# Attention in plain fp32 tile pairs, and modulation tiles turned by transposes, in a two-layer diffusion block

## The chip, the cores and the metric

The kernel runs on one core of a Trainium2 chip. The metric is the device time of one execution in microseconds (us). Five engines work side by side and meet through semaphores: TensorE (PE in the profile; its weight loads are PEld), VectorE (DVE), ScalarE (ACT), GpSimd (POOL) and SyncE (SP), which issues the transfers here. PE multiplies a stationary tile of up to 128 x 128 with a moving stream of columns and accumulates in eight PSUM banks of 128 x 512 fp32 numbers.

## The reference

A block of two transformer layers works on 256 latent tokens `x` and 256 context tokens `ctx`, width 1024. Each layer has its own modulation vectors, made from a condition vector `c` for the latents and `c_ctx` for the context:

```
mod_l = (silu(c)     @ ada_w[i] + ada_b[i])      # 6 x 1024
mod_c = (silu(c_ctx) @ ada_w[i] + ada_b[i])
h = rmsnorm(x) * (1 + scale) + shift             # scale, shift from mod
x = x + gate * attention(h)
x = x + gate * channel_mixer(norm and modulate again)
```

Layer 0 attends with 16 latent heads: queries and keys of 64 + 32 numbers, values of 64, built for each head from low-rank vectors. Latents see all 512 tokens, context tokens see the 256 context tokens. Its channel mixer is a dense SwiGLU. Layer 1 has 16 query heads of 64 on 4 key and value heads; latents see a window of 128 and the context, with a sink logit for each head in the softmax. Context tokens are no longer updated there. Its mixer is a mixture of eight SwiGLU experts, two per token. The output is the normed latent stream, in fp32.

## The kernel before

*Numbers.* Most matrix products are made of three streams at full rate: each fp32 operand is split into a rounded high part and a remainder (`_hi`, `_lo`, type fp32r), and `three` sums hi x hi, hi x lo and lo x hi. ScalarE makes the high parts with copies, VectorE the remainders with subtractions. A plain fp32 operand goes through PE too, but in two passes and more slowly.

*Stages.* Eight modulation tiles, layer-0 projections, layer-0 attention in pairs of heads, output projection, dense mixer, layer-1 projections, layer-1 attention in four quarters (one for each key head, with four query heads), output projection, experts. The first two of these stages and the two attentions are what the change touches.

*Modulation tiles.* A tile is 256 columns of `ada_w`. `ada_mms` makes it with 16 plain fp32 passes (8 chunks of the contraction, two vectors): chunk `kc` goes into PE's column tile `kc % 4`, 32 columns wide, so a bank's four groups of 32 partitions hold partial sums in their first two rows. ScalarE copies the bank to SBUF (`ada_rows`, `first_rows`), and `ada_turn` turns these rows into columns and adds the four partial sums in one product with a small 0/1 matrix `pair_sum`. ScalarE copies the resulting four numbers per partition to `mod_in` (`ada_cols_to`, L639). The first eight tiles (loop over `ADA_FIRST`) use two banks in turn: tile `a` waits for the columns of tile `a - 2`. The other tiles are spread over the attentions, one to every second unit: a unit with even number makes a tile (`ada_half`, which waits for the columns of the tile before), the unit after turns it.

*Layer-0 attention.* The loop over `M_UNITS` has six units for each pair of heads: latent queries 0 to 127, latent queries 128 to 255, and the context queries, for either head. For unit `u` PE turns the normalised probabilities with four transposes (`mla_turn`), issues the scores of unit `u + 2`, then a projection of the next pair (no projection in steps 2 and 4), then a modulation tile or its turn. Every third unit starts with the value product of the head before (`mla_pv`): 18 passes with all 128 value columns of the pair, of which ScalarE and VectorE use the 64 rows of that head (`mla_o_hi`, `mla_o_lo`). Around it, in the order of each engine's own list: VectorE takes the remainder of the turned tile (`mla_p_lo`), the maximum of the scores (`mla_max`), then projection work, the reciprocal (`mla_rsum`) and weight remainders (`mla_w_lo`); ScalarE takes the high part of the turned tile (`mla_p_hi`), the modulation copy, the exponentials (`mla_exp`); POOL multiplies by the reciprocal.

*Layer-1 attention.* The loop over `G_UNITS` has 32 units: head `u // 2`, query half `u % 2`. The order is the same: turn, scores of unit `u + 2` (`g_scores`: three streams of 512 keys and a product that adds the mask), part of the next quarter's query projection in steps 0 to 3, the rotation of those queries in step 4, modulation tile or turn. Keys stand twice (`k_hi`, `k_lo`), so that a head's queries meet a copy on their own partitions. Every second unit starts with a value product of 12 passes (`g_pv`). VectorE's order is remainder of the turned tile, maximum, sum and reciprocal, and in step 5 the rotary step of the next queries (`q_rope`, `q_low`), in steps 6 and 7 of the first two quarters a weight remainder (`qw_low`).

*Transfers.* SP issues all loads on one queue, in a fixed order; no list of it is part of the change. The first eight tiles' weights are loaded at L457.

Of the kernel before, what the change touches and what calls it, by code (L numbers as in the profile page):

```python
# [136 lines left out]
def build(nc, x_in, cols_in, ada_w, moe_w, mla_w, w_dq, w_dkv, w_o0, w_qkv, sinks, w_o1,  # L137
# [5 lines left out]
    with stack:  # L143
# [40 lines left out]
        pair_sum = place("pair_sum", [P, 2])  # L184
# [14 lines left out]
        sq_ring_at = cursor[0]  # L199
# [16 lines left out]
        mq_lo = place("mq_lo", [QKD, 2, T], f32r)  # L216
        assert cursor[0] <= w_hi0 + 2 * SLOT * 4
        mw_hi = place("mw_hi", [P, MW_COLS], f32r, at=w_hi0 + 2 * SLOT * 4)
        cursor[0] = w_lo0
        mv_hi = place("mv_hi", [P, 4, P], f32r)  # L220
        mv_lo = place("mv_lo", [P, 4, P], f32r)
        pl_hi = place("pl_hi", [P, 4, TL], f32r)
        pl_lo = place("pl_lo", [P, 4, TL], f32r)
# [4 lines left out]
        cursor[0] = ring0 + SLOTS * SLOT * 4  # L228
        gp = place("gp", [P, 3, T])
        gt_hi = place("gt_hi", [P, 4, TL], f32r)  # L230
        gt_lo = place("gt_lo", [P, 4, TL], f32r)
        assert cursor[0] <= ring0 + (SLOTS + 2) * SLOT * 4
        cursor[0] = ring0 + 2 * SLOTS * SLOT * 4
        gq_hi = place("gq_hi", [P, 2, 2, TL], f32r)
        gq_lo = place("gq_lo", [P, 2, 2, TL], f32r)
        assert cursor[0] <= ring0 + (2 * SLOTS + 1) * SLOT * 4, cursor[0]
        cursor[0] = sq_ring_at
        gq = place("gq", [P, 2, TL])
        g_rot = place("g_rot", [P, 2, TL])

# [13 lines left out]
        pc_hi = place("pc_hi", [P, 2, TL], f32r)  # L254
        pc_lo = place("pc_lo", [P, 2, TL], f32r)
# [15 lines left out]
        k_hi = place("k_hi", [P, 4, T], f32r)  # L271
        k_lo = place("k_lo", [P, 4, T], f32r)
        v_hi = place("v_hi", [P, 4, 256], f32r)
        v_lo = place("v_lo", [P, 4, 256], f32r)
# [51 lines left out]
        ADA_ROWS, ADA_TURNED = B[7][:, 0:ADA_W], B[7][:, ADA_W:ADA_W + 4]  # L326
        FIRST_BANKS = (B[7], B[0])
# [12 lines left out]
        s_pair = sem("pair_sum_set")  # L340
# [20 lines left out]
        def normed(key, step, n):  # L361
# [11 lines left out]
        m = {s: sem(f"mla_{s}") for s in ("w_hi", "w_lo", "proj", "q_f32", "k_hi", "k_lo", "v_hi", "v_lo", "rope",  # L373
                                          "q_hi", "q_lo", "scores", "max", "exp", "rsum", "normed",
                                          "turned", "p_hi", "p_lo", "pv", "o_hi", "o_lo")}
# [6 lines left out]
        s_kdup_hi = sem("k1_hi")  # L382
        s_kdup_lo = sem("k1_lo")
        s_kdup2 = sem("k1_copied")
        s_v1hi = sem("v1_hi")
        s_v1lo = sem("v1_lo")
        qw_full, qw_hi, qw_lo = sem("qw_full"), sem("qw_hi"), sem("qw_lo")
        g = {s: sem(f"gqa_{s}") for s in ("proj", "q_f32", "rot", "rope", "q_hi", "q_lo", "scores",
                                          "max", "nmax", "exp", "esink", "sum", "rsum", "normed", "turned",
                                          "p_hi", "p_lo", "pv", "o_hi", "o_lo")}  # L390
# [29 lines left out]
        G_T, G_PV, G_Q, G_ROT = (2, 3), 4, 5, 6  # L420
# [208 lines left out]
        def _(act):  # L629
# [8 lines left out]
            def ada_cols_to(layer, m0, turned=ADA_TURNED):  # L638
                act.copy(mod_in[layer][:, bass.ds(m0, 2), :], turned.rearrange("p (m v) -> p m v", v=2))\  # L639
                    .then_inc(ad["cols"], 1)  # L640

            def ada_first_rows(n):
                act.wait_ge(ada_first_mm, n + 1)
                act.copy(first_rows[n % 2][:, :], FIRST_BANKS[n % 2][:, 0:ADA_W]).then_inc(ad["rows"], 1)
# [8 lines left out]

            def ada_tile_cols(n, layer, m0):
                act.wait_ge(ad["turned"], n + (ADA_FIRST + 1))
                ada_cols_to(layer, m0)
# [49 lines left out]
            for n in range(ADA_FIRST):  # L706
                ada_first_rows(n)
                ada_first_cols(n)
# [25 lines left out]
            def mla_p_hi(u):  # L734
                act.wait_ge(m["turned"], u + 1)
                if u >= 3:
                    act.wait_ge(m["pv"], u // 3)
                turned, t = B[M_T[u % 2]], u % 3
                if t < 2:
                    act.copy(pl_hi[:, :, t * P:(t + 1) * P],  # L740
                             turned[:, :].rearrange("p (c q) -> p c q", c=4)).then_inc(m["p_hi"], 1)
                else:
                    act.copy(pc_hi[:, :, :], turned[:, :].rearrange("p (c q) -> p c q", c=2)).then_inc(m["p_hi"], 1)

            def mla_o_hi(h):
                act.wait_ge(m["pv"], h + 1)
                rows = slice(HD * (h % 2), HD * (h % 2 + 1))
                act.copy(h_hi[rows, h // 2, :], B[M_PV][rows, :]).then_inc(m["o_hi"], 1)
# [26 lines left out]
            def mla_v_hi(n):  # L775
                act.wait_ge(m["proj"], nth(n, 3))
                if n:
                    act.wait_ge(m["pv"], 2 * n)
                act.copy(mv_hi[:, :, :], B[M_KV][:, :].rearrange("p (t n) -> p t n", t=4)).then_inc(m["v_hi"], 1)

            def mla_ada_cols(k):
# [38 lines left out]
            for u in range(M_UNITS):  # L820
                n, step = divmod(u, 6)
                if step in (0, 3) and u:
                    mla_o_hi(u // 3 - 1)
# [1537 lines left out]
```

## Time and profile before

| | |
|---|---|
| median of 3 runs | 1531.35 us (1529.29 to 1539.78) |
| the profiled execution | 1545.28 us |
| its span in the trace | 1543.1 us |
| PE busy | 1424.0 us (92%), 8299 matmuls |
| PEld busy | 1197.1 us (78%) |
| VectorE busy | 851.1 us (55%) |
| ScalarE busy | 699.0 us (45%) |
| GpSimd busy | 171.1 us (11%) |
| mean granted clock of PE | 0.946 |

The profile is of one execution. Busy time is what an engine spent in instructions; an engine can be busy and yet not set the end. PE's matmuls are pipelined, so durations of neighbours overlap, and the distance from one start to the next is the better measure of their cost. "Idle before" with a releaser says how long an engine had stood idle and what let it go on. The granted clock is the share of PE's full speed that the chip allowed in a stretch.

### The profile page before, as it was taken

How to read it: one execution, taken by the hardware profiler on the slowest of the kernel's cores; microseconds unless marked ns; L12 is line 12 of the kernel's file. 1: busy time of each engine (PE TensorE's matmuls, PEld its weight loads, DVE VectorE, ACT ScalarE, POOL GpSimd, SP SyncE). 2: the span in 40 equal slices, each digit the busy share in tenths (PEclk: the TensorE clock that was granted, in tenths of full speed). 3: DMA queues.
4: the chain of work that ended last, by engine and by line, in shares of the span. 5: the costliest groups of instructions: out<-in, count | busy, mean ns of one | idle time of the engine just before them, and what ended most of it. 6: DMA issues, size and time to landing. Idle time of an engine off the chain costs nothing.

```text
span 1543.1 us, 22502 instructions
## 1 busy us (share of the span) xinstructions
PE 1424.0 (92%) x8299; PEld 1197.1 (78%) x8300; DVE 851.1 (55%) x1204; ACT 699.0 (45%) x1086; POOL 171.1 (11%) x145
## 2 busy tenths in 40 slices
PE   7889999897999999999889987888999999999987
PEld 3667878675888888888676666888998898898886
DVE  0557777544333242333655554357787887886443
ACT  2446565533221121212454444456676676666342
POOL 0012222200321312122012220000000000000000
PEclk9989999998999999999999889679999999999997
DMA  9303433541333243322024336239798889888340
GB/s 360 138 28 135 144 134 125 178 137 48 109 82 90 65 133 108 84 79 99 30 80 137 110 110 201 86 136 322 272 321 310 311 300 327 302 308 306 111 147 29
DMA packets 119671, 252.01 MB, mean 163 GB/s; under 512 B 7968, under 2 KB 81952, under 8 KB 118560
## 3 DMA queue, kind: packets, MB, share of 16 engines
q1 hardware_dynamic: 119584, 250.81, 48.0%
q8 instruction: 60, 0.98, 0.3%
q14 instruction: 27, 0.22, 0.0%
HBM read 249.74 MB, written 1.05 MB: 163 GB/s over the span
## 4 chain that ended last, share of the span: by engine, by line
PE 64%; DVE 14%; DMA 10%; ACT 6%; issue 5%; SPq 0%; ACTq 0%; POOL 0%; DVEq 0%; POOLq 0%
PE bank L1654 62%; DMA m_raw<-in_moe 8%; DVE m_lo L1510 4%; ACT m_hi L1020 2%; DVE pl_lo L1223 1%; DVE sq L1153 1%; DMA ada_raw<-in_ada 1%; PE bank L2010 1%; DMA first_w<-in_ada 1%; DVE nmax L1208 1%; DVE h_lo L1232 1%; DVE mw_lo L1237 1%; PE bank L2086 1%; DVE h_lo L1146 1%; ACT gt_hi L929 0%
## 5 line engine op out<-in xcount | busy, mean ns | idle before, releaser
L1510 DVE TENSOR_TENSOR m_lo<-m_raw,m_hi 128x1536 fp32r<-128x1536 f32 (+1 forms) x192 | 309.8, 1621 | 116.1 <-ACT m_hi L1020 114.3
L1020 ACT CAST m_hi<-m_raw 128x1536 fp32r<-128x1536 f32 (+1 forms) x192 | 263.2, 1374 | 152.0 <-DMA m_raw<-in_moe 80.1
L1654 PE MATMUL bank<-h_hi,w_hi 128*128 128x512 f32 (+1 forms) x544 | 213.3, 392 | 11.1 <-DVE h_lo L1146 11.1
L1654 PE MATMUL bank<-h_lo,w_hi 128*128 128x512 f32 (+1 forms) x544 | 210.1, 386 | 0.0
L1654 PE MATMUL bank<-h_hi,w_lo 128*128 128x512 f32 (+2 forms) x544 | 206.5, 387 | 0.0
L1654 PE MATMUL bank<-m_hi,xg_hi 128*128 128x384 f32 (+1 forms) x448 | 149.9, 335 | 4.5 <-DVE m_lo L1510 4.0
L1654 PE MATMUL bank<-m_lo,xg_hi 128*128 128x384 f32 (+1 forms) x448 | 146.6, 327 | 0.0
L1654 PE MATMUL bank<-m_hi,xg_lo 128*128 128x384 f32 (+1 forms) x448 | 146.5, 327 | 0.0
L1127 DVE TENSOR_TENSOR w_lo<-raw,w_hi 128x2048 fp32r<-128x2048 f32 (+4 forms) x49 | 112.7, 2304 | 50.6 <-ACT w_hi L877 33.4
L1654 PEld LDWEIGHTS bank<-h_hi,w_hi 128*128 128x128 f32 x544 | 103.6, 190 | 38.4 <-issue 11.7
L1654 PEld LDWEIGHTS bank<-h_lo,w_hi 128*128 128x128 f32 x544 | 103.8, 191 | 23.3 <-issue 0.7
L1654 PEld LDWEIGHTS bank<-h_hi,w_lo 128*128 128x128 f32 (+1 forms) x544 | 102.9, 189 | 22.3
L896 ACT ACTIVATE sil<-bank 128x512 f32<-128x512 f32 x22 | 13.2, 598 | 189.9 <-PE bank L1654 189.9
L1375 DVE TENSOR_TENSOR hid<-bank,sil 128x512 f32<-128x512 f32 x22 | 15.2, 692 | 150.0 <-ACT sil L896 150.0
L877 ACT CAST w_hi<-raw 128x2048 fp32r<-128x2048 f32 (+3 forms) x34 | 59.7, 1755 | 79.9 <-PE bank L1654 79.9
L1654 PEld LDWEIGHTS bank<-m_hi,xg_hi 128*128 128x128 f32 x448 | 86.4, 193 | 7.7 <-issue 4.9
L1654 PE MATMUL bank<-m_hi,sh_hi 128*128 128x512 f32 x198 | 80.0, 404 | 11.2 <-DVE m_lo L1510 10.2
L1654 PEld LDWEIGHTS bank<-m_lo,xg_hi 128*128 128x128 f32 x448 | 86.6, 193 | 0.2
L1341 DVE SCALAR_TENSOR_TENSOR x_t<-bank,mod,x_t 128x256 f32<-128x256 f32 x88 | 37.2, 478 | 89.4 <-PE bank L1654 89.4
L1654 PEld LDWEIGHTS bank<-m_hi,xg_lo 128*128 128x128 f32 x448 | 86.4, 193 | 0.0
L1654 PE MATMUL bank<-m_hi,sh_lo 128*128 128x512 f32 x198 | 78.6, 397 | 0.0
L1654 PE MATMUL bank<-m_lo,sh_hi 128*128 128x512 f32 x198 | 78.4, 396 | 0.0
(281 smaller groups left out, 2935.1 us busy)
## 6 DMA issues: line engine op xcount, KB each, us to landing
m_raw<-in_moe SPq DMA_DIRECT2D x144, 768.0 KB, 5.7
ada_raw<-in_ada SPq DMA_DIRECT2D x80, 512.0 KB, 4.5
m_raw<-in_moe SPq DMA_DIRECT2D x48, 512.0 KB, 3.8
raw<-in_ffn_w_gate_up SPq DMA_DIRECT2D x44, 512.0 KB, 4.9
first_w<-in_ada SPq DMA_DIRECT2D x8, 1024.0 KB, 15.9
mw_raw<-in_mla SPq DMA_DIRECT2D x8, 640.0 KB, 7.0
raw<-in_ffn_w_down SPq DMA_DIRECT2D x8, 576.0 KB, 4.5
raw<-in_ffn_w_down SPq DMA_DIRECT2D x12, 384.0 KB, 3.2
```

Source lines behind the costliest of these rows:

```text
L877: act.copy(w_hi[:, slot, 0:item_size(ITEMS[s % NITEMS])], raw[:, slot, 0:item_size(ITEMS[s % NITEMS])]).then_inc(split_hi, 1)
L1020: act.copy(m_hi[:, slot, 0:size], m_raw[:, slot, 0:size]).then_inc(mo["w_hi"], 1)
L1127: dve.tensor_tensor(w_lo[:, slot, 0:size], raw[:, slot, 0:size], w_hi[:, slot, 0:size].bitcast(f32), ALU.subtract).then_inc(split_lo, 1)
L1146: dve.scalar_tensor_tensor(out=dst_lo[:, kc, cs], in0=sq[:, home + kc, cs], scalar=shift(kc, v), in1=dst_hi[:, kc, cs].bitcast(f32), op0=A ...
L1153: dve.scalar_tensor_tensor(out=sq[:, home + kc, cs], in0=src(kc, cs), scalar=gains(kc, v), in1=bank[:, cs], op0=ALU.mult, op1=ALU.mult).th ...
L1208: dve.tensor_reduce(nmax[:, t, 0:1], B[u % 2][:, :], AX.X, ALU.max, negate=True).then_inc(m["max"], 1)
L1223: dve.tensor_tensor(pl_lo[:, :, cs], turned[:, :].rearrange("p (c q) -> p c q", c=4), pl_hi[:, :, cs].bitcast(f32), ALU.subtract).then_inc ...
L1232: dve.tensor_tensor(h_lo[rows, h // 2, :], B[M_PV][rows, :], h_hi[rows, h // 2, :].bitcast(f32), ALU.subtract).then_inc(m["o_lo"], 1)
L1237: dve.tensor_tensor(mw(mw_lo, part), mw(mw_raw[:, n % MW_RING], part), mw(mw_hi, part).bitcast(f32), ALU.subtract).then_inc(m["w_lo"], 1)
L1341: last = dve.scalar_tensor_tensor(out=x_t[:, mc, HALVES[v]], in0=bank[:, HALVES[v]], scalar=mod[layer][:, 8 * which + mc, v:v + 1], in1=x_ ...
L1510: dve.tensor_tensor(m_lo[:, slot, 0:cut], m_raw[:, slot, 0:cut], m_hi[:, slot, 0:cut].bitcast(f32), ALU.subtract).then_inc(mo["w_lo"], 1)
L1654: return pe.matmul(out_, lhs, rhs, start=start, stop=stop, skip_group_check=True)
```

## The change

1. *Modulation turn.* `ada_turn` turns the copied rows with two transposes instead of the product with `pair_sum`, which goes, with its set-up. The turned tile is 256 columns wide, and VectorE adds the partial sums and picks the rows in one reduction (`ada_cols`), which takes the place of ScalarE's copy. The first eight tiles use four banks instead of two. In the attention loops `ada_cols` stands behind the maximum of unit `u + 2` in VectorE's list; in layer 0 in even units, in layer 1 in odd ones.
2. *Value products.* Probabilities and values stay plain fp32 (`pl`, `pc`, `mv`; `gt`, `v1`), with one copy of each on ScalarE and no remainders. The new `two_heads` makes the product of two heads, alternating: head `j` goes into the column tile of 64 columns that starts at `64 * j`, with its own values only. A product is made once for each pair of heads, in layer 0 once in six units, in layer 1 once in four; the copies `o_hi` and `o_lo` take all 128 rows at once. Probabilities have two buffers, one per head.
3. *Layer-1 scores.* Queries and keys stay plain fp32 (`gq`, `kd`), with no high part and no remainder. `g_scores` runs once in two units and makes the scores of two heads: head `j` on the row tile of 64 rows that starts at `64 * j`, alternating, into two of four banks. Units now go through the two heads of a pair first (`head(u)`), so a pair of units is the same query half of two heads. Only one bank is left for turns, and the query rotation shares it.
4. *Order in layer 1.* VectorE's `q_rope` moves ahead of the maximum in step 5. The output weights of layer 1 keep the reference's order of rows.

The core of the diff:

```diff
-        FIRST_BANKS = (B[7], B[0])
+        FIRST_BANKS = (B[7], B[0], B[1], B[2])
-        G_T, G_PV, G_Q, G_ROT = (2, 3), 4, 5, 6
+        G_S, G_T, G_PV, G_Q = (0, 1, 3, 6), 2, 4, 5
+        def head(u):
+            return 2 * (u // 4) + u % 2
...
             def ada_first_rows(n):
                 act.wait_ge(ada_first_mm, n + 1)
+                if n >= 2:
+                    act.wait_ge(ad["turned"], n - 1)
...
-            def ada_first_cols(n):
-                act.wait_ge(ad["turned"], n + 1)
-                ada_cols_to(0, 2 * n, FIRST_BANKS[n % 2][:, ADA_W:ADA_W + 4])
+            def ada_cols(n, layer, m0, turned=ADA_TURNED):
+                dve.wait_ge(ad["turned"], n + 1)
+                dve.tensor_reduce(mod_in[layer][:, m0:m0 + 2, :],
+                                  turned.rearrange("p (m j r) -> p m r j", m=2, j=4)[:, :, 0:2, :], AX.X, ALU.add)\
+                   .then_inc(ad["cols"], 1)
...
                 for j in range(2):
-                    last = mm(turned[:, 2 * j:2 * j + 2], rows[:, j * P:(j + 1) * P],
-                              pair_sum[:, :], True, True)
+                    last = pe.transpose(turned[:, j * P:(j + 1) * P], rows[:, j * P:(j + 1) * P], ident[:, :])
...
-            pe.wait_ge(s_pair, 5)
             for a in range(ADA_FIRST):
                 pe.wait_ge(first_full[a], 16)
-                if a >= 2:
-                    pe.wait_ge(ad["cols"], a - 1)
+                if a >= 4:
+                    pe.wait_ge(ad["cols"], a - 3)
...
+            def two_heads(bank, cs, v_of, p_of, blocks):
+                for b in range(blocks):
+                    for j in range(2):
+                        last = mm(bank[HD * j:HD * (j + 1), cs], v_of(b, j), p_of(b, j), b == 0, b == blocks - 1)
+                return last
+
+            def mla_pv(n):
+                pe.wait_ge(m["p"], 6 * n + 6)
+                pe.wait_ge(m["v"], n + 1)
+                if n:
+                    pe.wait_ge(m["o_lo"], n)
+                two_heads(B[M_PV], LAT, lambda b, j: mv[:, b, HD * j:HD * (j + 1)], lambda b, j: pl[:, j, b, :], 4)
+                two_heads(B[M_PV], CTX, lambda b, j: mv[:, 2 + b, HD * j:HD * (j + 1)],
+                          lambda b, j: pc[:, j, b, :], 2).then_inc(m["pv"], 1)
...
(VectorE's list in layer 0)
-                if step in (0, 3) and u:
-                    mla_o_lo(u // 3 - 1)
-                mla_p_lo(u)
+                if step == 0 and u:
+                    mla_o_lo(n - 1)
                 if u + 2 < M_UNITS:
                     mla_max(u + 2)
+                if u % 2 == 0 and u:
+                    mla_ada_cols(u // 2 - 1)
...
             def g_scores(u):
...
+                pe.wait_ge(g["rope"], 3 * n + 3)
+                if u >= 4:
+                    pe.wait_ge(g["exp"], u - 2)
+                qs = slice(tt * P, (tt + 1) * P)
+                for j in range(2):
+                    rows = slice(HD * j, HD * (j + 1))
+                    mm(B[G_S[(u + j) % 4]][:, :], gq[rows, n % 2, jj, qs], kd[rows, n, :], True, False)
+                for j in range(2):
+                    mm(B[G_S[(u + j) % 4]][:, (1 - tt) * P:(2 - tt) * P], ident_r[:, :], mask_r[:, tt, :], False, True)\
+                        .then_inc(g["scores"], 1)
...
             def g_turn(u):
                 pe.wait_ge(g["normed"], u + 1)
-                if u >= 2:
-                    pe.wait_ge(g["p_lo"], u - 1)
+                if u:
+                    pe.wait_ge(g["p"], u)
+                if u >= 5:
+                    pe.wait_ge(g["rope"], 3 * min((u + 3) // 8, 3) + 1)
...
(VectorE's list in layer 1)
-                if u % 2 == 0 and u:
-                    g_o_lo(u // 2 - 1)
-                g_p_lo(u)
+                if step == 5 and n < 3:
+                    q_rope(n + 1)
+                if u % 4 == 0 and u:
+                    g_o_lo(u // 4 - 1)
                 if u + 2 < G_UNITS:
                     g_max(u + 2)
-                if step == 5 and n < 3:
-                    q_rope(n + 1)
+                if u >= 3 and u % 2:
+                    g_ada_cols(u // 2 - 1)
                 if u + 2 < G_UNITS:
                     g_rsum(u + 2)
-                if step == 5 and n < 3:
-                    q_low(n + 1)
                 if step in (6, 7) and n < 2:
                     qw_low(n + 2, step - 6)
...
(PE's list in layer 1)
-                if u % 2 == 0 and u:
-                    g_pv(u // 2 - 1)
+                if u % 4 == 0 and u:
+                    g_pv(u // 4 - 1)
                 g_turn(u)
-                if u + 2 < G_UNITS:
+                if u % 2 == 0 and u + 2 < G_UNITS:
                     g_scores(u + 2)
```

## Rows read from the trace of the kernel before

**Rows 1.** The page: the chain that ended last, share by engine.

```profile
PE 64%; DVE 14%; DMA 10%; ACT 6%; issue 5%; SPq 0%; ACTq 0%; POOL 0%; DVEq 0%; POOLq 0%
```

**Rows 2.** The chain of waits in order of time: start, us, what.

```profile
178.82 5.99 PE bank L1654 x49
...
204.68 5.99 PE bank L1654 x49
```

**Rows 3.** Timeline, first tiles: start, us, engine, line, operation, tiles, [idle before, releaser].

```profile
20.43 1.93 PE L1654 MATMUL bank<-first_w,c_pad 128*32 128x256 f32 x16 [0.34 <-ACT mod_in L639]
...
36.53 1.93 PE L1654 MATMUL bank<-first_w,c_pad 128*32 128x256 f32 x16 [0.34 <-ACT mod_in L639]
...
40.98 0.16 ACT L639 COPY mod_in<-bank 128x4 f32<-128x4 f32 x1 [1.10 <-PE bank L1654]
...
44.63 0.77 PE L1654 MATMUL bank<-h_hi,w_hi 128*128 128x512 f32 x1 [3.68 <-DVE h_lo L1146]
```

**Rows 4.** One tile's view, the first tiles' weights: issues (us), then landing.

```profile
L457 SPq DMA_DIRECT2D first_w<-in_ada x8: 439/594/857, 3.6 to 8.3; - x8
...
DMA to landing us min/median/max: 9.4/15.9/22.8
```

**Rows 5.** Timeline, parts of one pair of heads in layer 0.

```profile
182.40 0.36 PE L1654 MATMUL bank<-pl_hi,mv_hi 128*128 128x256 f32 x1
...
184.63 0.60 PE L1795 MATMUL bank<-ident,mp 128*128 128x128 f32 x4
...
187.94 1.07 PE L1654 MATMUL bank<-ada_raw,c_pad 128*32 128x256 f32 x16
188.94 0.66 PE L1795 MATMUL bank<-ident,mp 128*128 128x128 f32 x4
...
193.92 1.07 PE L1654 MATMUL bank<-ada_raw,c_pad 128*32 128x256 f32 x16 [0.70 <-ACT mod_in L639]
...
201.99 0.47 PE L1654 MATMUL bank<-mk_hi,mq_hi 96*128 96x512 f32 x1 [0.60 <-DVE mk_lo L1242]
```

**Rows 6.** Timeline, layer 1: the rotation of a quarter's queries, then a modulation turn.

```profile
816.89 1.13 PE L1654 MATMUL bank<-gq,rot_gqa 128*128 128x512 f32 x2 [0.31 <-ACT gq L948]
817.85 0.50 PE L1654 MATMUL bank<-pair_sum,ada_rows 128*128 128x2 f32 x4
```

**Rows 7.** Timeline, layer 1: first turns of quarters one and four, last value pass.

```profile
794.42 1.12 PE L2010 MATMUL bank<-ident,gp 128*128 128x128 f32 x4 [5.08 <-POOL gp L624]
...
911.35 1.06 PE L2010 MATMUL bank<-ident,gp 128*128 128x128 f32 x4
...
940.16 0.28 PE L1654 MATMUL bank<-gt_hi,v_lo 128*128 128x256 f32 x1
```

**Rows 8.** Timeline, layer 1: a weight remainder, then parts of the last quarter.

```profile
829.04 1.21 DVE L1453 TENSOR_TENSOR w_lo<-raw,w_hi 128x1024 fp32r<-128x1024 f32 x1
...
925.16 0.68 DVE L1424 TENSOR_REDUCE mraw<-bank 128x1 f32<-128x512 f32 x1
925.73 0.38 PE L1654 MATMUL bank<-gt_hi,v_hi 128*128 128x256 f32 x1
...
927.26 0.60 PE L2010 MATMUL bank<-ident,gp 128*128 128x128 f32 x4
927.32 0.17 DVE L1434 RECIPROCAL rsum<-mraw 128x1 f32<-128x1 f32 x1
...
927.79 0.49 PE L1654 MATMUL bank<-k_hi,gq_hi 64*128 64x512 f32 x1
...
928.84 0.57 PE L1654 MATMUL bank<-pair_sum,ada_rows 128*128 128x2 f32 x4
...
931.73 1.07 PE L1654 MATMUL bank<-ada_raw,c_pad 128*32 128x256 f32 x16 [0.68 <-ACT mod_in L639]
```

**Rows 9.** Windows, PE alone, layer 1: us, busy (instructions), granted clock, DMA share, GB/s.

```profile
822.00:825.00 3.00, 1.38 (x12) 1.00 0.90 292
...
828.00:831.00 3.00, 3.00 (x16) 0.50 0.00 0
```

More of the change, by code:

```diff
@@ L216, in build @@
         mq_lo = place("mq_lo", [QKD, 2, T], f32r)
+        mv = place("mv", [P, 4, P])
         assert cursor[0] <= w_hi0 + 2 * SLOT * 4
@@ L219, in build @@
         cursor[0] = w_lo0
[L220 to L223, printed above, removed]
+        pl = place("pl", [P, 2, 4, TL])
         assert cursor[0] <= w_lo0 + 2 * SLOT * 4
@@ L270, in build @@
         cursor[0] = mla0
[L271 to L274, printed above, removed]
+        kd = place("kd", [P, 4, T])
+        v1 = place("v1", [P, 4, 256])
         att1_end = cursor[0]
@@ L381, in build @@
         s_krope1 = sem("k1_rope_steps")
[L382 to L386, printed above, removed]
+        s_kd = sem("k1_doubled")
+        s_v1 = sem("v1_f32")
         qw_full, qw_hi, qw_lo = sem("qw_full"), sem("qw_hi"), sem("qw_lo")
-        g = {s: sem(f"gqa_{s}") for s in ("proj", "q_f32", "rot", "rope", "q_hi", "q_lo", "scores",
-                                          "max", "nmax", "exp", "esink", "sum", "rsum", "normed", "turned",
-                                          "p_hi", "p_lo", "pv", "o_hi", "o_lo")}
+        g = {s: sem(f"gqa_{s}") for s in ("proj", "q_f32", "rot", "rope", "scores", "max", "nmax", "exp", "esink",
+                                          "sum", "rsum", "normed", "turned", "p", "pv", "o_hi", "o_lo")}
         s_lgp = sem("logits_done")
@@ L1176, in _ @@
             dve.memset(c_pad[:, :, :], 0.0).then_inc(s_pad, 1)
-            dve.memset(pair_sum[:, :], 0.0).then_inc(s_pair, 1)
-            dve.wait_ge(s_pair, 1)
-            dve.wait_ge(s_id, 16)
-            for j in range(4):
-                rows = slice(32 * j, 32 * (j + 1))
-                dve.tensor_copy(pair_sum[rows, :], ident[rows, 32 * j:32 * j + 2]).then_inc(s_pair, 1)
             root("n01", T)
@@ L1318, in _ @@
                     mla_rsum(u + 2)
-                if step == 0:
-                    mla_v_lo(n)
-                    if n + 1 < PAIRS:
-                        mla_w_lo(n + 1, 3)
+                if step == 0 and n + 1 < PAIRS:
+                    mla_w_lo(n + 1, 3)
                 if n + 2 < PAIRS and step in (1, 2, 4):
@@ L1863, in _ @@
                 n, step = divmod(u, 6)
-                if step in (0, 3) and u:
-                    mla_pv(u // 3 - 1)
+                if step == 0 and u:
+                    mla_pv(n - 1)
                 mla_turn(u)
```

315 lines of the change are left out of this document (110 added, 205 removed).

## The prediction

> **What bounds the kernel now.** I read the page first, then the chain of waits, then the timeline of three stretches. The page's chain shows that TensorE (PE) sets the end for 64% of the span, and VectorE, transfers and ScalarE for most of the rest [rows 1]. So fewer PE cycles pay only where PE itself comes last, and the change touches three stretches that differ in this.
>
> The first eight modulation tiles (to 44.6 us) are a loop through two engines: tile, turn, a ScalarE copy of the columns, and only then the next tile but one. The last tile starts at 36.53 and its columns are there at 41.14 [rows 3], while its weights landed by 8.3 + 22.8 = 31.1 [rows 4]. The loop is late, not the transfer.
>
> Layer 0's attention repeats every 25.86 us per pair of heads [rows 2]. PE waits there only 0.70 us before one modulation tile, for its predecessor's columns, and 0.60 us before one score product, for VectorE [rows 5].
>
> Layer 1's attention runs from 794.42 to about 940.4, 146.0 us, of which the last quarter, with no projections beside it, takes 29 [rows 7]. There the softmax chain on VectorE, ScalarE and GpSimd (POOL) is nearly as long as PE's work, and after a stretch in which PE was busy 1.38 of 3 us the granted clock stands at 0.50, the lower of TensorE's two levels, 1.2 against 2.4 GHz [rows 9].
>
> **The change, part by part.** An fp32 product goes in two passes. The rotation shows them: 512 columns in 0.96 for both, 0.48 each [rows 6], so 0.24 per 256 columns. That holds what it takes to get in and out; for long runs of passes I take 0.22 each, and 0.15 once per run. That four column tiles run side by side is shown too: sixteen 256-column fp32 passes of a modulation tile take 1.00, four turns of 0.21 to 0.25 and not sixteen [rows 5].
>
> *First tiles.* Today the third tile starts at 20.43 and the last at 36.53 [rows 3]: five steps of 3.22, of which 1.9 are the tile, 0.34 the wait for the columns and the rest, 1.0, the turn. With four banks a tile waits for the columns of the tile four before it, so the loop opens, and PE's own pace is the tile and the turn. At this clock two transposes take half of the 1.12 in which four of them ran [rows 7], say 0.6, so the pace becomes 2.5. The third tile starts when the first turn is through; by 0.4 less of turning and the wait that goes, that is about 19.9, and the last starts at 19.9 + 5 x 2.5 = 32.4, after its landing. It ends at 34.3; the row copy (0.5 with its handover), 0.6 of turning and 0.2 for the reduction give 35.6 instead of 41.14: -5.5. The reduction over 16 numbers is not in the trace; its bounds are nothing and the 0.68 of a 512-column reduction [rows 8], and I take 0.2, by the 0.16 of the column copy and the 0.17 of the reciprocal [rows 3, 8]. The norm and the first product behind it (44.63) follow the columns as now [rows 3]. Bounds: -3 if the turn costs as much as now (pace 2.9, and 0.4 more at the end), -7 if the landing alone decides. Dropping the pair_sum set-up costs and gains nothing: it lies under the first load.
>
> *Layer 0, products with values.* Two heads now cost 2 x 2.23 = 4.46 per pair [rows 5]. After: 24 passes of 256 columns, two at a time, 12 x 0.22, and 0.15 for getting into and out of the tiles: 2.8, a gain of 1.66. Of the turns, three a pair, each becomes two transposes, half of the 0.60 of four [rows 5], in place of the four passes of 0.50 [rows 6]; overlapped with their neighbours I take 0.25 for the three.
>
> *Layer 0, the moved column copy.* The copy leaves ScalarE, where it came right after a copy out of a turn, for VectorE, where it stands behind the next unit's maximum. That maximum waits for the scores PE has just issued. A tile that follows scores directly (steps 2 and 4 of six) therefore starts 1.2 after the scores at the least, by 0.7 for the maximum, 0.2 for the columns and, as an estimate, 0.15 for a handover either way; in step 2 VectorE is also still busy with a weight remainder, which I put at 0.3. The waits become 1.5 and 1.1, and 0.25 before the score product remains: 2.8 against 1.3 today. Queued behind that tile on PE are the next turn and scores, and through them the whole chain. Net per pair: -1.66 - 0.25 + 1.5, and a further -0.7 (an estimate, half of the 1.3 that PE waits today), since the chain starts earlier when VectorE no longer forms the remainder of each turned tile ahead of the maxima: -1.1. Seven such periods give -7.8. At the end the last product no longer waits for a remainder queued behind a weight remainder on VectorE, by 1.2 for that one [rows 8] and 0.6 for its own an estimate of -1.8, while the weight transfer ahead of it stays. Together -9.6. Bounds: -22 if all waits are covered, +10 if the two tiles ran one after the other.
>
> *Layer 1, PE's work.* Scores take 1.05 a unit, behind a turn of 0.53 [rows 8]. Three streams go out of that, each half an fp32 pass, 0.24, and two passes of 0.48 for two units come in, with a second mask product, 0.1: 1.05 - 0.72 + 0.96 + 0.1 = 1.4 for both against 2.1. The value product falls from 1.53 a head [rows 8] to 8 x 0.22 + 0.2 = 1.95 for two. Row tiles side by side are in no row of before. They lie between nothing saved (0.96 more per pair) and full overlap; I take full overlap, by the column tiles.
>
> The Trainium skill, "TensorE: Matmul & The Clock Gate", section "Measured speedup vs the span model", has four row tiles at 3.07 times, not four. Taken as the same share of the ideal for two, an estimate, the pair's passes would take 1.25 instead of 0.96, 16 x 0.29 = 4.6 us more in all, and the sum 1527. No run here shows it yet.
>
> *Layer 1, the moved copy.* Here it is worse. Scores come in pairs every second unit, and the column reduction stands behind the maximum of the second of them. That maximum follows the whole softmax chain of the first, as VectorE takes units in order: 2.33 from the start of a maximum to the end of the reciprocal [rows 8], then 0.68 + 0.25 + 0.2 + 0.15. So the modulation tile starts 3.6 after the scores; today it waits 0.68 [rows 8]. Where the query projection lies between (steps 0 to 3 of the first three quarters), its 24 passes of 0.12 (the 18 of a head's value product take 2.23 [rows 5]) cover this, and two units take 2 x 0.53 + 1.4 + 2.9 + 1.0 + 0.3 = 6.65. Elsewhere they take as long, 0.53 + 1.4 + 0.1 + 3.6 + 1.0 (the tile, 1.07 [rows 8]), with PE idle for 3 of them. Step 5 also has the rotary step of the next queries ahead of the maximum, and the turn waits for its first operation, since the rotation now uses the turns' bank. Its three operations are 512 columns each, and I estimate each like the 0.68 of the reduction [rows 8]: 2.0, so 8.6 for steps 4 and 5. Steps 6 and 7 hold a weight remainder of 1.2 in the first two quarters [rows 8]: 7.85. At full clock a quarter is 2 x 6.65 + 8.6 + 7.85 + 2 x 1.95 = 33.6, the third 32.4, the last (three such pairs of units, two products, an end of 3) 27, and 3 for the start at the lower clock: 33.6 x 2 + 32.4 + 27 + 3 = 130, which is -16 against 146.0.
>
> *The clock.* PE idled 1.6 of 3 us, and afterwards the clock stood at 0.50 [rows 9]. After the change each quarter has idle stretches of 1.7, 2 and 4 us in steps 5 to 7, and the last quarter one of 3 in every 6.65. At half clock each piece takes as much again, so two tiles cost 0.9 more each, a turn and scores 1.5, a product 1.8, and I add 0.4 for the start of the next quarter: 5.5, three times. The last quarter wholly at the lower level would be 13 longer; I take half of it, 6. Together +22, and layer 1 comes to +6. Bounds: -16 and +15.
>
> *Costed at nothing.* The doubled keys and the plain value copies run under the value projection, the remainders that go were off PE's path, and one bank for turns has a copy of 0.6 under 0.6 or more of other PE work; uncovered it would cost up to 0.6 a unit. No load is moved on its queue.
>
> Sum: -5.5 - 9.6 + 6 = -9.1. The profiled execution took 1545.28 (span 1543.1 and 2.2 around it), 13.9 above the median of the runs, 1531.35; the difference goes onto the median: 1522.
>
> **Rivals.**
> 1. The clock holds in layer 1, since the paired tiles keep PE dense between its waits. Then layer 1 keeps its -16: -5.5 - 9.6 - 16 = -31, 1500. For it: waits of 0.68 do not bring the clock down around them (the tile behind one takes 1.07 [rows 8]). Against: 1.6 of 3 idle did [rows 9].
> 2. Slower: the moved column copy lets the clock fall in layer 0 too. Idle time of 1.5 and 1.1 takes the place of 0.70 and 0.60. If a quarter of the pair, 6.5, then runs at half clock, less some 3 of waits in it, a pair costs 3.5 more; this outweighs all gains from three of seven pairs on, and in all seven gives +24.5 - 9.1: 1547. Against it: behind today's wait of 0.70 the tile takes 1.07, as behind none [rows 5].
> 3. Tiles run one after the other. Rows alone: 16 x 0.96 = +15, 1537. Rows and columns: a further 8 x 2.6 + 8 x 1.8 = 35, 1572. Against it: the modulation tile [rows 5].
> 4. The change gives only the first tiles, as new waits take up all else: 1526. This lies inside the forecast's own range, 1510 to 1533.
>
> **How the numbers follow.** Forecast (with 4) 0.51, rival 1 0.25, rival 2 0.12, rival 3 0.12 (rows alone 0.08). A measurement of this kernel can tell 1%, 15.3 us, from no change. Faster (below 1516) is rival 1 and a fifth of the forecast: 0.35. Slower (above 1547) is half of rival 2, all of rival 3 with columns and a little of the rest: 0.13. The remaining 0.52 is within 1%. The range that leaves out one in ten at either end is 1498 to 1546.
>
> **What would show it.** The last first tile's columns near 35.6. A pair period near 24.7, with value products of 2.8 and waits of 1.5 and 1.1 for the column reduction. In layer 1: score passes in pairs, a wait near 3 before the modulation tiles, and a granted clock below today's in the last quarter. I am wrong if the clock stays full there, if those waits are short, or if paired passes start one after the other.

## The result, and the profile after

| | before | after |
|---|---|---|
| median | 1536.2 us (20 runs, 1529.29 to 1545.5) | 1531.32 us (20 runs, 1524.12 to 1536.47) |
| ratio after / before | | 0.9959, 95% interval 0.994 to 0.9977 |
| span of the profiled execution | 1543.1 us | 1524.7 us |

The change makes the kernel 0.4% faster, some 6 us by the ratio (the medians lie 4.9 apart); it is one of the cases within 1%. The forecast was 1522. Over half of the 9.3 us between that and the measured median is the kernel before itself: its median is 1536.2 over twenty runs, where the three runs at hand gave 1531.35. The two profiled spans differ by 18.4 us, nearly four times what the medians do, so a single pair of traces overstates this change. Other executions below show where.

The page of the changed kernel, busy time and the chain that ended last:

```profile
PE 1377.8 (90%) x8011; PEld 1129.0 (74%) x8012; DVE 785.3 (52%) x1135; ACT 682.4 (45%) x1008; POOL 172.7 (11%) x145
...
PE 76%; DVE 10%; DMA 6%; issue 4%; ACT 4%; SPq 0%; POOL 0%; ACTq 0%; DVEq 0%; POOLq 0%
```

PE lost 46 us of busy time (1424.0 to 1377.8) and VectorE 66. The chain that rests on PE grew from 64% to 76% [rows 1].

The first tiles of the changed kernel, timeline (they answer to [rows 3]):

```profile
23.35 1.07 PE L1572 MATMUL bank<-first_w,c_pad 128*32 128x256 f32 x16 [1.05 <-DMA first_w<-in_ada]
...
30.82 1.07 PE L1572 MATMUL bank<-first_w,c_pad 128*32 128x256 f32 x16 [0.70 <-DMA first_w<-in_ada]
...
32.86 0.17 DVE L1131 TENSOR_REDUCE mod_in<-bank 128x4 f32<-128x16 f32 x1 [0.39 <-PE bank L1600]
...
37.40 0.77 PE L1572 MATMUL bank<-h_hi,w_hi 128*128 128x512 f32 x1 [4.58 <-DVE h_lo L1094]
```

Four of the eight tiles take 1.07 here, the others 1.42 to 1.93; in the first trace of the kernel before all eight took 1.93 or 1.94. The two tiles shown wait for their weights. The last columns are there at 33.03 (41.14 before, near 35.6 was forecast), the first projection product starts at 37.40 (44.63 before).

Layer 0, the chain of waits: two pairs of heads apart by one period, 24.95 us against 25.86 [rows 2]:

```profile
194.12 3.33 PE bank L1572 x27
...
219.07 3.33 PE bank L1572 x27
```

And the timeline of that pair:

```profile
190.58 0.47 PE L1572 MATMUL bank<-mk_hi,mq_hi 96*128 96x512 f32 x1 [0.19 <-DVE mk_lo L1181]
...
192.46 1.07 PE L1572 MATMUL bank<-ada_raw,c_pad 128*32 128x256 f32 x16 [0.95 <-DVE mod_in L1131]
...
197.62 1.95 PE L1572 MATMUL bank<-pl,mv 128*64 128x256 f32 x16
199.40 1.03 PE L1572 MATMUL bank<-pc,mv 128*64 128x256 f32 x8
200.37 0.66 PE L1711 MATMUL bank<-ident,mp 128*128 128x128 f32 x4
...
210.25 1.07 PE L1572 MATMUL bank<-ada_raw,c_pad 128*32 128x256 f32 x16 [1.41 <-DVE mod_in L1131]
```

The product of two heads takes 200.37 - 197.62 = 2.75 instead of 4.46. Against that stand waits of 1.41 and 0.95 for the columns, now VectorE's (`mod_in`), where there were 0.70 and none.

Layer 1 in the changed kernel. First, two of the things that PE waited for from the first turn to the end of the attention (us in total, times, longest):

```profile
PE bank L1572 <- DVE mod_in L1131: 24.1, 9, 3.8
...
PE bank L1929 <- DVE g_rot L1381: 4.9, 3, 1.6
```

Then a score pair of the last quarter and what follows it:

```profile
894.08 1.13 PE L1572 MATMUL bank<-kd,gq 64*128 64x512 f32 x4
...
895.14 0.44 PE L1572 MATMUL bank<-mask_r,ident_r 128*128 128x128 f32 x2
...
895.50 0.69 DVE L1356 TENSOR_REDUCE mraw<-bank 128x1 f32<-128x512 f32 x1 [1.06 <-PE bank L1572]
...
897.66 0.16 DVE L1366 RECIPROCAL rsum<-mraw 128x1 f32<-128x1 f32 x1
897.74 0.67 DVE L1356 TENSOR_REDUCE mraw<-bank 128x1 f32<-128x512 f32 x1
...
898.58 0.17 DVE L1131 TENSOR_REDUCE mod_in<-bank 128x4 f32<-128x16 f32 x1
...
898.89 1.40 PE L1572 MATMUL bank<-ada_raw,c_pad 128*32 128x256 f32 x16 [2.64 <-DVE mod_in L1131]
```

Four passes of 512 columns, two for each of two heads, take 1.06 to the mask: the row tiles run side by side. Then VectorE does the first unit's maximum, waits through its softmax, does the second unit's maximum, and only then the columns. And the windows of PE alone (us, busy and instructions, granted clock, DMA share, GB/s), behind such a wait in the first quarter:

```profile
813.00:816.00 3.00, 0.53 (x8) 0.69 0.00 0
816.00:819.00 3.00, 3.00 (x24) 0.50 0.05 5
```

PE was busy 0.53 of 3 us, and the clock then stood at 0.50 for the value product, 3.68 in that place, 1.95 where the clock is full. The Trainium skill, "TensorE: Matmul & The Clock Gate", section "HAM oscillation — how this bites in real kernels", describes such a fall of the clock by waits between bursts of products, there for transfers; here the wait is for another engine, and the granted clock of these windows agrees.

### The profile page after: what moved, and what is told of

It reads as the page before. It is cut to its first block, busy times and chain, and to the rows that moved or that the text cites. A ratio compares the mean times of both kernels' runs of the same rounds, so it can differ in the third digit from the quotient of the medians.

```text
span 1524.7 us, 21733 instructions
## 1 busy us (share of the span) xinstructions
PE 1377.8 (90%) x8011; PEld 1129.0 (74%) x8012; DVE 785.3 (52%) x1135; ACT 682.4 (45%) x1008; POOL 172.7 (11%) x145
## 4 chain that ended last, share of the span: by engine, by line
PE 76%; DVE 10%; DMA 6%; issue 4%; ACT 4%; SPq 0%; POOL 0%; ACTq 0%; DVEq 0%; POOLq 0%
PE bank L1572 72%; DMA m_raw<-in_moe 4%; DVE m_lo L1428 3%; ACT m_hi L968 1%; PE bank L1711 1%; DMA first_w<-in_ada 1%; DVE nmax L1159 1%; PE bank L1929 1%; DVE sq L1101 1%; DVE mraw L1356 1%; DMA raw<-in_mla_w_dkv 1%; DMA ada_raw<-in_ada 1%; PE bank L2003 1%; DVE h_lo L1094 1%; PE bank L2072 0%
## 5 line engine op out<-in xcount | busy, mean ns | idle before, releaser
L1572 PE MATMUL bank<-ada_raw,c_pad 128*32 128x256 f32 x640 | 49.0, 423 | 49.1 <-DVE mod_in L1131 42.1
L1279 DVE SCALAR_TENSOR_TENSOR x_t<-bank,mod,x_t 128x256 f32<-128x256 f32 x88 | 37.2, 478 | 90.5 <-PE bank L1572 90.5
```

Source lines behind the costliest of these rows:

```text
L1279: last = dve.scalar_tensor_tensor(out=x_t[:, mc, HALVES[v]], in0=bank[:, HALVES[v]], scalar=mod[layer][:, 8 * which + mc, v:v + 1], in1=x_ ...
L1572: return pe.matmul(out_, lhs, rhs, start=start, stop=stop, skip_group_check=True)
```

## The experiments

Each kernel was traced once. The table gives the time between marks, each the start of a first row of its kind: first projection product, first turn of layer 0, first product of output projection 0, first turn of layer 1, first product of output projection 1, end. The column ahead of layer 1 holds output projection 0, the dense mixer and layer 1's projections.

| kernel | to first product | projections 0 | attention 0 | ahead of layer 1 | attention 1 | rest | ratio to before (interval) |
|---|---|---|---|---|---|---|---|
| before | 44.6 | 58.9 | 212.4 | 478.5 | 152.0 | 596.6 | 1 |
| again_before | 40.2 | 59.7 | 211.9 | 478.9 | 149.2 | 595.8 | 0.9995 (0.9974 to 1.0015) |
| first_only | 39.5 | 62.8 | 210.5 | 478.4 | 152.3 | 600.1 | 1.0003 (0.9986 to 1.0021) |
| first_only_2 | 37.3 | 58.9 | 213.4 | 480.5 | 152.4 | 592.1 | 1.0007 (0.9989 to 1.0025) |
| after | 37.4 | 59.5 | 205.4 | 478.9 | 152.9 | 590.6 | 0.9959 (0.994 to 0.9977) |
| again_after | 37.2 | 58.2 | 204.9 | 478.9 | 153.2 | 592.4 | 0.9944 (0.9921 to 0.9968) |
| no_first | 40.0 | 62.7 | 203.7 | 477.9 | 154.6 | 596.5 | 0.9955 (0.9929 to 0.998) |
| cols_l0 | 37.0 | 58.4 | 198.9 | 478.0 | 152.9 | 594.1 | 0.9893 (0.9869 to 0.9918) |
| old_turns | 37.8 | 58.9 | 198.5 | 478.6 | 141.6 | 592.0 | 0.9825 (0.9788 to 0.9862) |
| keep_busy | 37.3 | 62.8 | 203.7 | 478.2 | 141.1 | 591.0 | 0.9834 (0.9789 to 0.988) |
| cols_early | 37.1 | 58.2 | 198.4 | 478.4 | 123.6 | 592.9 | 0.9719 (0.9696 to 0.9741) |
| rope_early | 37.1 | 58.9 | 196.0 | 477.9 | 128.4 | 592.8 | 0.9714 (0.9677 to 0.9751) |

### Both kernels again

No edit. These two are second traces.

> The kernel before, unchanged, for a second trace of it. The two traces at hand differ by 18.4 us in span, of which 12.4 are there when layer 1's output projection starts and 6.0 come in the experts, which the change does not touch; the medians differ by only 4.9. Theory 1, the experts differ from one execution to the next: what lies ahead of the output projection takes within 1 us of the 946.5 of the first trace, and the rest, 596.6 there, differs by several us. Theory 2, the front differs too: the start of that projection moves by 3 us or more.

> The changed kernel, unchanged, for a second trace of it. Theory 1 (the front is repeatable, the experts vary): layer 1's output projection starts within 1 us of 934.1 again, and the experts take up to 10 us more than the 590.6 of the first trace. Theory 2 (the front varies, by the clock in layer 1's attention): that start moves by 3 us or more. Theory 3 (time won ahead of the experts is lost in them, since their weights arrive at a given rate): over these traces the experts are the longer, the earlier they start.

Measured: 1537.79 and 1527.97 us. For the kernel before the front is not repeatable: the first product came at 40.24, 4.4 us earlier than in the trace that the forecast rests on, and attention 1 was 2.8 shorter. Layer 1's output projection started 6.6 earlier, so theory 2 holds for this kernel. In the changed kernel that start moved by 1.7, between its theories 1 and 2. The first tiles of that second trace, timeline:

```profile
21.52 1.07 PE L1654 MATMUL bank<-first_w,c_pad 128*32 128x256 f32 x16 [0.34 <-DMA first_w<-in_ada]
...
26.42 1.07 PE L1654 MATMUL bank<-first_w,c_pad 128*32 128x256 f32 x16 [0.87 <-DMA first_w<-in_ada]
...
32.14 1.94 PE L1654 MATMUL bank<-first_w,c_pad 128*32 128x256 f32 x16 [0.34 <-ACT mod_in L639]
...
40.24 0.76 PE L1654 MATMUL bank<-h_hi,w_hi 128*128 128x512 f32 x1 [3.68 <-DVE h_lo L1146]
```

With the old loop, too, some tiles take 1.07, and these wait for weights in part. In the first trace all eight took 1.93 or 1.94. The windows of PE around the tiles of the second trace put the two durations beside the two clocks, 1.07 at 1.00 and 1.94 at 0.50:

```profile
21.00:24.00 3.00, 1.84 (x26) 1.00 1.02 426
...
30.00:33.00 3.00, 2.66 (x21) 0.50 1.09 355
```

In the first trace the same window does not show the low clock, though its tiles take 1.93:

```profile
30.00:33.00 3.00, 2.88 (x20) 1.00 1.09 356
```

So that the clock was low there is inferred from the durations and not read from the profile. The rest behind attention 1, whose work no kernel here changes, lay between 590.6 and 600.1 over all traces; so a difference of a few microseconds in one pair of spans says nothing. Theory 3, that what is won ahead of the experts is lost in them, finds no support: the rest took 592.9 where it started earliest (`cols_early`, below). For the changed kernel the first two columns and attention 1 repeat within 1.3 us.

### The first tiles alone, and the change without them

`first_only` and `first_only_2` are one and the same kernel: the kernel before with the new first tiles, the attentions' tiles turned as of old.

```diff
-        FIRST_BANKS = (B[7], B[0])
+        FIRST_BANKS = (B[7], B[0], B[1], B[2])
...
-                if a >= 2:
-                    pe.wait_ge(ad["cols"], a - 1)
+                if a >= 4:
+                    pe.wait_ge(ad["cols"], a - 3)
...
+            def first_turn(n):
...
+                    last = pe.transpose(turned[:, j * P:(j + 1) * P], rows[:, j * P:(j + 1) * P], ident[:, :])
```

`no_first` is the changed kernel with these lines, ScalarE's columns and `pair_sum` put back for the first eight tiles only.

> The kernel before with the change's first eight modulation tiles alone: four banks, two transposes for a turn, VectorE's reduction. The forecast said 5.5 us for this step, the traces show the first projection product 7.2 us earlier (37.40 against 44.63). If a gain at the front reaches the end, 7 us less in all, ratio 0.995. If the later stages give it back (transfers of the attention's weights that do not move, or the experts), the first product starts 7 us earlier and the end moves by under 3.

> The changed kernel with the first eight modulation tiles as they were before: two banks, the 0/1 product, ScalarE's columns. Theory 1: the loop was late in the forecast's trace because TensorE's clock was at its lower level there (1.93 a tile against 1.07 elsewhere); at full clock the tiles wait for their weights, as in the second trace of the kernel before, and the step is worth nothing in the end: within 3 us of the changed kernel (1528 to 1531). Theory 2, the step is worth its 5.5 to 7 us, and the 0 of it alone was chance: 5 us or more above the changed kernel, at the kernel before.

> The kernel before with the new first tiles alone, a second time, for its trace and time. Theory 1 (the step is worth nothing at the end): ratio 1.000 within 0.002 again, the first projection product between 37 and 40. Theory 2 (worth 5.5): ratio 0.9965 or less.

Measured: 1538.51, 1533.24 and 1539.12 us; ratios 1.0003, 0.9955 and 1.0007. Alone the step gives nothing, twice, and without it the change keeps its 0.9955. So it is worth at most 2.1 us (the lower end of the first interval). The traces fit theory 1 of `no_first` in the main point: with the old loop and some tiles at 1.07, the first product comes at 40.0 and 40.2; with the new loop at 39.5 in one trace and between 37.0 and 37.8 in eight. In these traces the front gains some 3 us, and the ends don't show it; where that goes isn't settled. The projections that follow don't give it back: they took 58.9 to 62.7 behind the old loop and 58.2 to 62.8 behind the new one.

### The columns earlier in VectorE's list

`cols_early` is the changed kernel with the column reduction moved, in both layers; `cols_l0` moves it in layer 0 only (the first part of the diff).

```diff
+                if u % 2 == 0 and u:
+                    mla_ada_cols(u // 2 - 1)
                 if u + 2 < M_UNITS:
                     mla_max(u + 2)
-                if u % 2 == 0 and u:
-                    mla_ada_cols(u // 2 - 1)
...
                 if u + 2 < G_UNITS:
                     g_max(u + 2)
-                if u >= 3 and u % 2:
+                if u >= 2 and u % 2 == 0:
                     g_ada_cols(u // 2 - 1)
```

> The changed kernel with one thing moved in VectorE's list: the column reduction ahead of the maximum in layer 0, and in layer 1 in the unit before, between the maximum and the sum. My theory, that the reduction stood behind the maximum and held up the modulation tiles on TensorE: the waits of 1.4 and 0.95 in each pair of layer 0 shrink below 0.5, the period falls from 24.95 to 23.5, and in layer 1 the nine waits of 24.1 us in all shrink to under 10 and the clock stays up: 10 us or more of layer 0 and 15 of layer 1, 25 less than the changed kernel. Rival, the softmax chain is as long as the wait: the waits turn up at the next turn, for GpSimd's product, and under 8 us are won in all.

> The changed kernel with the column reduction moved ahead of the maximum in layer 0 only; layer 1 as changed. If the two layers add up, 6 to 8 us less than the changed kernel (its layer-0 attention took 205 in two traces, the one with both moves 198), and the other 29 us of the early columns are layer 1's. If layer 1 pays back what comes earlier, less than 3.

Measured: 1495.12 and 1521.68 us, ratios 0.9719 and 0.9893. Both moves together are 33 to 36 us below the changed kernel (1527.97 and 1531.32), layer 0 alone 6 to 10; attention 1 stays at 152.9 there, so the two layers add up. What PE waited for in layer 1's attention under `cols_early`:

```profile
PE bank L1929 <- POOL gp L612: 8.0, 5, 5.0
PE bank L1600 <- ACT ada_rows L634: 5.6, 5, 1.6
PE bank L1929 <- DVE g_rot L1381: 4.9, 3, 1.6
PE bank L1572 <- DMA ada_raw<-in_ada: 4.1, 4, 2.9
PE bank L1572 <- DVE mod_in L1131: 1.1, 3, 0.4
```

And a tile of the last quarter, with its columns now ahead of the second maximum, and the window around it:

```profile
869.42 0.17 DVE L1131 TENSOR_REDUCE mod_in<-bank 128x4 f32<-128x16 f32 x1
...
869.73 1.07 PE L1572 MATMUL bank<-ada_raw,c_pad 128*32 128x256 f32 x16 [0.42 <-DVE mod_in L1131]
```

```profile
868.00:880.00 12.00, 9.84 (x82) 1.00 0.54 179
```

The wait for columns fell from 24.1 to 1.1, and the clock stays up: over all of attention 1 the granted clock was 0.95, against 0.82 in the changed kernel and 0.88 in the kernel before. Attention 1 fell by 29 (152.9 to 123.6), attention 0 by 7. That is nearly twice the 15 which I expected of layer 1, and less than the 10 expected of layer 0. The rival, that the softmax chain is as long as the wait, falls: its waits (GpSimd's `gp`, of which 5.0 is the first turn) grew to 3 beside that. In layer 0 PE's waits for columns fell from 13.7 us to 4.1 over some six pairs of heads. The chain of waits now runs through transfers of modulation weights there, once in two pairs at first, so the reduction is no longer all that is late:

```profile
133.00 6.89 DMA ada_raw<-in_ada
...
181.75 7.13 DMA ada_raw<-in_ada
```

### The old turns with the new products

The changed kernel with `pair_sum` and ScalarE's copy of the columns back in both attentions:

```diff
(ScalarE's lists, layer 0 and layer 1)
+                elif u:
+                    mla_ada_cols(u // 2 - 1)
...
+                elif u >= 3:
+                    g_ada_cols(u // 2 - 1)
...
(VectorE's lists)
-                if u % 2 == 0 and u:
-                    mla_ada_cols(u // 2 - 1)
...
-                if u >= 3 and u % 2:
-                    g_ada_cols(u // 2 - 1)
...
(PE's turn)
+                if turned is None:
+                    for j in range(2):
+                        last = mm(ADA_TURNED[:, 2 * j:2 * j + 2], rows[:, j * P:(j + 1) * P],
+                                  pair_sum[:, :], True, True)
```

> The changed kernel with the paired products, but with the old turn of the modulation tiles in both attentions: the product with the 0/1 matrix and ScalarE's copy of the columns at its old place. The first eight tiles stay as changed. Theory 1, the moved column reduction is what takes the products' gain back: layer 1's attention falls from 153 to 130 or less, layer 0's from 205 to 198, and the whole is 30 us or more below the kernel before. Theory 2, the gain of the early columns came from the reduction on VectorE as such and the products bring little: layer 1 stays above 145.

Measured: 1511.22 us, ratio 0.9825. Layer 0 came out as theory 1 has it (198.5), layer 1 between the two theories (141.6), and the whole is some 27 us below the kernel before by the ratio, not 30. The products do bring their time; the moved reduction takes 7 us of it in layer 0 and 11 in layer 1. Why layer 1 stays above 130 stands in its waits and in one tile of its last quarter:

```profile
PE bank L1595 <- ACT mod_in L639: 12.5, 9, 1.7
```

```profile
883.41 0.67 DVE L1382 TENSOR_REDUCE mraw<-bank 128x1 f32<-128x512 f32 x1
883.47 0.17 ACT L639 COPY mod_in<-bank 128x4 f32<-128x4 f32 x1
883.78 1.07 PE L1595 MATMUL bank<-ada_raw,c_pad 128*32 128x256 f32 x16 [1.66 <-ACT mod_in L639]
```

ScalarE's copy, too, stands behind its own softmax work, 1.66 instead of 2.64 late. The granted clock of attention 1 was 0.86 here, so part of the loss is the clock's again.

### PE kept busy in its waits

The changed kernel, with products of no use put ahead of the nine late tiles and of the turn in step 5:

```diff
+            def fill(k, u):
+                for _ in range(k):
+                    mm(B[G_S[u % 4]][:, 0:TL], ident[:, :], kd[:, 0, 0:TL], True, True)
...
+                if step == 5 and n < 3:
+                    fill(3, u - 1)
                 g_turn(u)
...
+                    if u < G_UNITS - 1 and (n == 3 or step in (5, 7)):
+                        fill(8 if step == 7 and n < 2 else 5, u)
                     for h in range(2):
                         ada_half(ADA_MLA + u // 2, h)
```

> The changed kernel, with products nobody reads put on TensorE where it waits for columns in layer 1 (ahead of the modulation tile in steps 5 and 7 and in the last quarter, nine places, five to eight passes of some 0.45 us; three more ahead of the turn in step 5). They go into a score bank whose scores have been used. The waits stay as long, only TensorE isn't idle in them. Theory clock (the forecast put 22 us of layer 1 down to half-clock stretches that follow the idle ones): the granted clock stays at 1.0 and the stretch from the first turn to the output projection falls from 153 to 135 or less. Rival, the waits alone are the loss: it stays within 5 of 153.

Measured: 1514.51 us, ratio 0.9834; attention 1 took 141.1, 12 less than the changed kernel's, and the whole 17 less. Added work made the kernel faster. One of the nine places, and two windows:

```profile
886.95 2.32 PE L1572 MATMUL bank<-kd,ident 128*128 128x256 f32 x10
...
889.43 0.17 DVE L1131 TENSOR_REDUCE mod_in<-bank 128x4 f32<-128x16 f32 x1
889.75 1.07 PE L1572 MATMUL bank<-ada_raw,c_pad 128*32 128x256 f32 x16 [0.48 <-DVE mod_in L1131]
...
896.15 1.07 PE L1572 MATMUL bank<-ada_raw,c_pad 128*32 128x256 f32 x16 [0.48 <-DVE mod_in L1131]
```

```profile
813.00:816.00 3.00, 2.68 (x25) 1.00 0.00 0
...
888.00:891.00 3.00, 2.52 (x24) 1.00 0.00 1
```

The wait is about as long as before (2.8 against 2.64), 2.32 of it filled and 0.48 left, and the clock stays at 1.00. Two units take 896.15 - 889.75 = 6.40 here. Over all of attention 1 the granted clock was 0.95, as in `cols_early`. The result lies between the two expectations, 135 and 148: the clock cost 12 us of layer 1. What remains above `cols_early` (141.1 against 123.6) is, by that difference, in the main the waiting itself; the waits for transfers of modulation weights also grew, from 2.5 in the changed kernel to 6.2.

### The rotary step's first operation earlier

This is `cols_early` with `q_rope` split: its first operation, `q_rope_first`, moves one step ahead, the other two stay.

```diff
                     g_ada_cols(u // 2 - 1)
+                if step == 4 and n < 3:
+                    q_rope_first(n + 1)
                 if u + 2 < G_UNITS:
                     g_rsum(u + 2)
```

> The kernel with the early columns (1495.1 us), and with the first operation of the queries' rotary step one step earlier in VectorE's list, behind the columns and ahead of the sum, so that the turn behind it doesn't wait for the rotation's bank. Its trace has three such waits of 1.6 us: 4.9 us less in layer 1 if that is all, 1490. Rival: the sum and the reciprocal behind it come 0.7 later and through them the softmax chain, and what is won is under 2 us.

Measured: 1493.97 us, ratio 0.9714 against 0.9719 for `cols_early`: no gain that can be told, as the rival says. The wait for the rotation fell by 2.0, not by 4.9, and the one for ScalarE's rows grew from 5.6. Attention 1 took 4.8 longer in this trace (128.4 against 123.6), at a granted clock of 0.91 against 0.95; why the clock was lower isn't settled.

```profile
PE bank L1605 <- ACT ada_rows L634: 6.8, 5, 2.0
...
PE bank L1934 <- DVE g_rot L1381: 2.9, 3, 1.0
```

## Why the prediction was right or wrong

**First tiles, -5.5: wrong.** The step reads "The loop is late, not the transfer". It took the 1.93 of [rows 3] for the tile's price, and so the lower clock for the clock of every execution, although [rows 5] show the same sixteen passes in 1.07. In the second trace four of the eight tiles take 1.07, three of them wait for their weights, and 4.4 us of the supposed loss are gone without any change. What the new loop still gains at the front, some 3 us, does not reach the end: alone the step is worth 0 (ratios 1.0003 and 1.0007), and why those 3 us are lost stays open. The hint was to hand: one form of instruction had two durations in one trace, and the trace itself ran 13.9 above the median from which its terms were then subtracted. The Trainium skill, "TensorE: Matmul & The Clock Gate", section "What's actually happening", says that how many of a kernel's first products run at the lower clock varies from run to run; by their durations, eight tiles of 1.93 to 1.94 in one trace of the kernel before and four at 1.07 in the next agree.

**Layer 0, -9.6: right in mechanism, 2.6 too much.** Attention 0 fell by 7.0 (212.4 and 211.9 to 205.4 and 204.9). The product of a pair took 2.75 (2.8 was forecast), the waits 1.41 and 0.95 (1.5 and 1.1), the one before the scores 0.19 (0.25), the period 24.95 (24.7). Two terms are mis-sized: a period gained 0.91, not 1.1, and outside the seven periods the stage gained only 7.0 - 7 x 0.91 = 0.6, not 1.8. Rival 2, the clock falling here, did not come true: it stood at 1.00 from 128 to 280 us in both kernels.

**Layer 1, the work of PE: right.** The paired scores took 1.06 for both units (0.96 was the estimate), the value product 1.95 (1.95). By the ratio in the Trainium skill, "TensorE: Matmul & The Clock Gate", section "Measured speedup vs the span model", the estimate was 1.25; the measured 1.06 is nearer to full overlap, and decides. Rival 3 falls.

**Layer 1, waits and clock: right in direction, both sizes off.** The tile started 898.89 - 895.14 = 3.75 after the score passes, 3.6 was forecast. In all, attention 1 took 149.2 to 152.4 in four traces with the old attentions and 152.9 to 154.6 in four with the new: some 2 us more, where the sum had 6. Two errors largely cancel there. With the clock held (`keep_busy`) it takes 141.1, which is 10 less than the old one's mean of 151.5 and not 16; so the waits cost more than I counted. And the clock costs 153 - 141 = 12, not 22. The old attention pays for the clock too, at a granted clock of 0.88 and 0.90 over this stage. Rival 1, the clock holding, is what `keep_busy` made happen by force; by itself it did not.

**The sum.** With the runs' sizes it reads 0 - 7 + 2 = -5; measured is 0.41% of 1536, some 6.3 (3.5 to 9.2). That -9.1 lies just inside this interval is luck: gains put 5.5 and 2.6 too high stand against a loss in layer 1 put 4 too high. So the forecast failed by its first term, and the absolute 1522 also by the median of three runs that it was set against (1531.35, over twenty runs 1536.2). Rival 4, in which only the first tiles remain, has it the wrong way round: they give nothing, and layer 0 gives it all.

**Where the expected gain went.** The products alone would give 17 to 20 us more than the kernel got (`old_turns`, 1511.22 against 1527.97 and 1531.32). They are given back by one reduction of 0.17 us that stands behind a maximum in VectorE's list. This the forecast saw, and priced; what it didn't do is ask how much the other order would bring, and that is 33 to 36 us.

## What to carry to other kernels

When a small step moves to another engine, what matters is what stands ahead of it in that engine's list, not its duration: a 0.17 us reduction cost 33 to 36 us by its place, and putting it into the time in which VectorE waits anyway gave it back. PE's waits in layer 1 were paid twice here, once as waits and again at half clock behind them (12 us), so the price of a wait is to be asked at both clocks. And before a duration is built on, look for the same form of instruction elsewhere in the trace; where two durations stand beside each other, find out which clock each had, and take a second execution for a stretch at the start.

## What the runs showed that was not expected

- The kernel before ran its first eight modulation tiles at 1.93 to 1.94 us each in one execution, and four of them at 1.07 in another; its first projection product moved by 4.4 us. The profile's clock rows show 1.00 for the first of these stretches, so the durations tell more there than the rows.
- Products that nobody reads, some 28 us of them (60, at 2.32 for five), made the kernel 13 to 17 us faster (1514.51 against 1527.97 and 1531.32), since the clock then stood at 1.00 where it had been 0.69 and 0.50.
- Two fp32 heads on two row tiles of 64 took 1.06 for 4 passes of 512 columns, where 2 passes on one tile take 0.96 [rows 6]; 24 passes of 256 columns on two column tiles of 64 took 2.75, 0.115 for each pass.
- From the first turn to the last value pass layer 1 took 118.4 with the columns early, less than the 130 that the forecast gave for a clock that does not fall in the waits.
